# Long convolution: the filter sums and the small spectrum move from Pool to VectorE, and the work around them is put in another order

**Profiler page.** The page is one execution under the profiler, slowest core; times in us unless marked ns, Lnnn a source line. Parts: engine busy times, 40 slices in busy tenths (PEclk is TensorE's granted clock), DMA queues, the critical chain, the costliest instruction groups (busy, mean ns, idle before and its releaser), DMA issues. The chain is left out here.

```text
span 5614.9 us, 72727 instructions
## 1 busy us (share of the span) xinstructions
PE 4748.8 (85%) x30112; PEld 3497.2 (62%) x30112; DVE 2472.5 (44%) x3567; ACT 880.9 (16%) x1548; POOL 466.8 (8%) x400
## 2 busy tenths in 40 slices
PE   5999799827888758999989899687777689999897
PEld 3655488716778735777755555376666457777554
DVE  6573577675776633222200133456666332222002
ACT  2000266622222202000000200011111020000001
POOL 0000100000000001112100000022222011111000
PEclk7999899958999979999999999788888899999998
DMA  4453100010000011111021122200000211110210
GB/s 155 147 178 114 32 7 5 12 54 6 0 0 0 3 52 60 41 41 37 30 75 31 52 71 71 89 33 26 34 9 26 98 64 37 37 37 31 74 41 34
DMA packets 220360, 272.99 MB, mean 49 GB/s; under 512 B 17472, under 2 KB 175529, under 8 KB 219082
## 3 DMA queue, kind: packets, MB, share of 16 engines
q1 hardware_dynamic: 206538, 207.39, 11.5%
q10 hardware_dynamic: 13408, 54.41, 2.4%
q0 software_dynamic: 288, 9.44, 0.4%
HBM read 216.56 MB, written 51.51 MB: 48 GB/s over the span
## 5 line engine op out<-in xcount | busy, mean ns | idle before, releaser
L443 PE MATMUL acc<-arena 128*128 128x384 f32 x5088 | 1665.3, 490 | 120.1 <-DMA arena<-in_ffn_w 41.6
L443 PEld LDWEIGHTS acc<-arena 128*128 128x128 f32 x5088 | 973.8, 192 | 799.5 <-issue 139.4
L640 PE MATMUL acc<-arena 128*128 128x288 f32 x4928 | 1204.9, 408 | 38.4 <-ACT arena L336 24.5
L640 PEld LDWEIGHTS acc<-arena 128*128 128x128 f32 x4928 | 941.2, 191 | 302.5 <-issue 38.3
L545 DVE SCALAR_TENSOR_TENSOR arena<-acc,arena 128x128 f32<-128x128 f32 (+3 forms) x96 | 47.5, 515 | 820.3 <-PE acc L443 820.3
L2104 PE MATMUL acc<-arena 128*128 128x256 f32 x1280 | 296.0, 394 | 95.1 <-DVE arena L2307 92.5
L2104 PEld LDWEIGHTS acc<-arena 128*128 128x128 f32 x1280 | 252.2, 198 | 136.7 <-DVE arena L2307 95.3
L1466 PE MATMUL acc<-arena 64*64 64x128 f32 (+1 forms) x3456 | 187.7, 248 | 71.4 <-DVE arena L1668 40.8
L272 DVE SCALAR_TENSOR_TENSOR arena<-arena 128x512 f32<-128x512 f32 x336 | 237.6, 748 | 13.7 <-issue 0.5
L1076 DVE TENSOR_REDUCE arena<-acc 128x1 f32<-128x1280 f32 (+1 forms) x144 | 195.5, 1358 | 101.8 <-PE acc L1002 94.6
L323 ACT ACTIVATE arena<-arena 128x1152 f32<-128x1152 f32 x40 | 46.0, 1161 | 1203.8 <-PEq L400 728.2
(11 more groups left out here) (308 smaller groups left out, 5512.9 us busy)
## 6 DMA issues: line engine op xcount, KB each, us to landing
arena<-in_ffn_w SPq DMA_DIRECT2D x44, 1024.0 KB, 5.3
arena<-in_ada_w SPq DMA_DIRECT2D x20, 2048.0 KB, 10.2
arena<-in_ffn_w SPq DMA_DIRECT2D x16, 1408.0 KB, 7.1
scratch_z_d<-arena ACTq DMA_DIRECT2D x24, 576.0 KB, 2.8
arena<-scratch_z_d SPq DMA_DIRECT2D x12, 1152.0 KB, 6.9
arena<-in_hy_w_in SPq DMA_DIRECT2D x24, 512.0 KB, 3.7
arena<-in_ab_w_in SPq DMA_DIRECT2D x22, 512.0 KB, 4.2
scratch_x_d<-arena POOLq DMA_DIRECT2D x2, 4608.0 KB, 17.8
```

Source lines behind the costliest of these rows:

```text
L443: last = pe.matmul(k.bank(tc, TC), slab[j][:, kt, :], src(kt)[:, tc * TC:(tc + 1) * TC], start=(kt == 0), stop=(kt == n_k - 1))
L640: last = pe.matmul(acc(w, m)[:, s, :], left[:, kt, :], right[:, kt, s * TS:(s + 1) * TS], start=(kt == 0), stop=(kt == 3))
```

**Timings so far.**

- time of the program, median of 3 runs: 5625.49 us (5624.23 to 5628.31)
- the profiled execution, its own time: 5616.66 us
- its span, first to last instruction: 5614.9 us
- granted TensorE clock, mean of the span: 0.922
- busy in the span: PE, DVE, ACT, POOL: 4748.8, 2472.5, 880.9, 466.8 us
- `stage_hyena`, from 3647.5 to 4400 us: 752.5 us
- busy in it: PE, DVE, ACT, POOL: 557.25, 488.27, 101.16, 163.96 us

**Reference program.**

```python
def _bidir_long_conv(u, h_fwd, h_bwd, bias):
    L = u.shape[1]
    kern = jnp.concatenate([h_fwd, jnp.zeros((1, h_fwd.shape[1]), h_fwd.dtype), h_bwd[:0:-1]], axis=0)
    uf32 = u.astype(jnp.float32)
    uf = jnp.fft.rfft(uf32, n=2 * L, axis=1)
    kf = jnp.fft.rfft(kern, axis=0)
    y = jnp.fft.irfft(uf * kf[None], n=2 * L, axis=1)[:, :L]
    return (y + uf32 * bias.astype(jnp.float32)).astype(u.dtype)
...
    filt = _hyena_filters(L, lp)
    u = x1 * _bidir_long_conv(v, filt[:, 0, 0], filt[:, 0, 1], lp['bias'][0])
    u = x2 * _bidir_long_conv(u, filt[:, 1, 0], filt[:, 1, 1], lp['bias'][1])
```

**Modification.** Pool has no part in `stage_hyena` any more. ScalarE copies both groups of sums of each half whole into `hl[f]` (one buffer for each half), and VectorE's `responses` now makes all of `resp[f]` in six passes. It stands behind `back` instead of ahead of it. The two products of the short spectrum are VectorE's too. The bias is added in the filter's first tap (a matmul with one row, `unit` by `biasr`), so that the gate is one multiplication for each of the two blocks of channels, straight out of PSUM. `ws` now has sums in partitions 0 to 63 and differences in 64 to 127, so each FL step is a pair of matmuls on the two halves of the rows, into two different banks. P1 moves behind FL3, and P3 behind I1. In the stage before, `raw` is loaded for both orders on both halves (two loads of twice the size) and Pool makes `ws` in four passes of 64 partitions instead of two of 128.

```diff
             def filt(x, j):
...
+                a, b = claim(f"{x}FL{j}")
+                for n, t in enumerate((2 * j, 2 * j + 1)):
+                    to = slice(n * Q, (n + 1) * Q)
+                    if t:
+                        pe.matmul(a[:, to], hd[half(0), every4(t)], ws[half(0), o, c], start=True, stop=True)
+                        last = pe.matmul(b[:, to], hd[half(1), every4(t)], ws[half(1), o, c], start=True, stop=True)
+                    else:
+                        first_taps(x, a[:, to], b[:, to], 0)
...
+            def first_taps(x, s, d, n):
+
+                o, c = x % 2, chans(x // 2)
+                pe.matmul(d, hx[:, n + 1, :], ws[:, o, c], start=True, stop=True)
+                pe.matmul(s, hx[:, n, :], ws[:, o, c], start=True, stop=False)
+                return pe.matmul(s, unit[64 * o:64 * o + 1, :], biasr[64 * o:64 * o + 1, c],
+                                 start=False, stop=True)
...
             def responses(x, f):
-                a, _ = banks(f"{x}H{f}A")
+
                 dve.wait_ge(act_s.sem, act_s.at(f"{x}H{f}A"))
-                if (x, f) != (0, 0):
-                    dve.wait_ge(pool_s.sem, pool_s.at(f"{x}l0" if f else f"{x - 1}l1"))
-                tt(hl[:, 0, :], a, och, ALU.add)
-                tt(hl[:, 2, :], a, och, ALU.subtract).then_inc(dve_s.sem, 1)
+                near, odd, far, turned = (hl[f][:, n, :] for n in range(4))
+                tt(hs[f][:, 0, :], near, far, ALU.add)
+                tt(hs[f][:, 1, :], near, far, ALU.subtract)
+                dve.drain()
+                tt(resp[f][:, 0:5:4, :], two(hs[f][:, 0, :]), two(odd), ALU.add)
...
-                spectrum(x, 0)
-                product(x, 0)
-                if nxt:
-                    responses(nxt, 0)
-                back(x, 0)
-                spectrum(x, 1)
-                product(x, 1)
-                if nxt:
-                    responses(nxt, 1)
-                back(x, 1)
...
+                for f in range(2):
+                    spectrum(x, f)
+                    product(x, f)
+                    back(x, f)
+                    if nxt and f == 0:
+                        responses(nxt, 0)
                 if nxt:
                     responses(nxt, 1)
...
+                for m in range(QT):
+                    p = jobs.index(f"{x}I{m}") % 4
+                    dve.wait_ge(pe_s.sem, pe_s.at(f"{x}I{m}"))
+                    by_token = g[:, m, NP_:T].rearrange("p (b r) -> p b r", r=4)
+                    tt(by_token, k.psum[:, 1024 * p:1024 * p + 1024].rearrange("p (r b) -> p b r", r=4), by_token, ALU.mult).then_inc(dve_s.sem, 1)
```

More of the change, by code:

```diff
@@ L1934, in _ @@
             dve.memset(hx, 0.0)
+            dve.memset(unit, 0.0)
+            dve.drain()
+            dve.memset(unit[:, 0:1], 1.0)
             dve.wait_ge(copied, 1)
             for n, tile in ((0, hd[:, NP_:NP_ + 509:4]), (2, hd[:, 0:NP_])):
[L1937 to L1941, removed]
+                for r in range(2):
+                    h = slice(64 * r, 64 * r + 64)
+                    dve.tensor_copy(hx[h, n + r, 1:128], tile[h, 1:128])
+                    dve.tensor_scalar(hx[h, n + r, 0:1], tile[h, 0:1], 0.5, None, ALU.mult)
+                    dve.tensor_scalar(hx[h, n + 1 - r, 0:1], tile[h, 0:1], 0.5, None, ALU.mult)
 class Marks:
@@ L1962, in stage_hyena @@
     two = lambda t: t.rearrange("p (c n) -> p c n", c=2)
-    hl = k.tiles(HL0, 4, 512)
+    hl = [k.tiles(HL0 + 2048 * f, 4, 512) for f in range(2)]
+    hs = [k.tiles(AB0 + 1024 * f, 2, 512) for f in range(2)]
     resp = [k.tiles(RH0 + 2048 * f, 8, Q) for f in range(2)]
@@ L1986, in filter_marks, with response_marks @@
         dve_n.append(f"{x}w{j}")
+    def response_marks(x):
+        for f in range(2):
+            jobs.extend([f"{x}H{f}B", f"{x}H{f}A"])
+            act_n.extend([f"{x}H{f}B", f"{x}H{f}A"])
     for j in range(4):
         filter_marks(0, j)
[L1990 to L1994, removed]
+    response_marks(0)
+    dve_n.extend(["0h0", "0h1"])
     for x in range(N):
         nxt = x + 1 if x + 1 < N else None
+        for j in range(2 if nxt else 0):
+            filter_marks(nxt, j)
+        jobs.extend([f"{x}T0", f"{x}T1"])
+        act_n.extend([f"{x}T0", f"{x}T1"])
+        for j in range(2, 4 if nxt else 2):
+            filter_marks(nxt, j)
         jobs.append(f"{x}P1")
@@ L2131, in _ @@
                 u, nxt = source(x), x + 1 if x + 1 < N else None
[L2132 to L2142, removed]
                 if nxt:
@@ L2148, in _ @@
                     if o:
-                        pe.wait_ge(dve_s.sem, dve_s.at(f"{x - 1}e{2 * m + 1}"))
+                        pe.wait_ge(dve_s.sem, dve_s.at(f"{x - 1}e{m}"))
+                    else:
+                        pe.wait_ge(v_in, 16 * (i + 1))
                     for t in range(8):
@@ L2175, in _ @@
                         respond(nxt, f)
[L2176 to L2182, removed]
                 pe.wait_ge(dve_s.sem, dve_s.at(f"{x}z1"))
@@ L2190, in _ @@
                                                  it[:, c, r, f, :], start=(n == 0), stop=(n == 3))
-                        last.then_inc(pe_s.sem, 1)
+                    last.then_inc(pe_s.sem, 1)
+                a, _ = claim(f"{x}P3")
+                pe.wait_ge(dve_s.sem, dve_s.at(f"{x}pa"))
+                for m in range(QT):
+                    for c in range(2):
+                        last = pe.matmul(a[:, m * 128:(m + 1) * 128], pa[:, c, m * 128:(m + 1) * 128], ptab[:, 2 + c, :],
+                                         start=(c == 0), stop=(c == 1))
+                last.then_inc(pe_s.sem, 1)
         @block.scalar
@@ L2347, in _ @@
                 i, o = divmod(x, 2)
-                u, g, nxt = source(x), gate(x), x + 1 if x + 1 < N else None
-                bias = lambda m: k.col("hbias", 8 * o + i * QT + m)
+                g, nxt = gate(x), x + 1 if x + 1 < N else None
+                if nxt:
+                    for j in range(4):
+                        windows(nxt, j)
                 a, b = banks(f"{x}P1")
```

182 lines of the change are left out of this document (71 added, 111 removed).

**Effect.** The kernel now needs 2.7% less time.

The changed kernel takes 5477.12 us (median of 4 runs, 5468.38 to 5480.74); the kernel before, timed between them on the same chip, 5626.9. The ratio is 0.973, with a 95% interval of 0.9713 to 0.9747. The forecast was 5484.

What follows compares the result with a forecast made beforehand. It took one chain through a round as the bound, TensorE waiting for VectorE's second `spectrum` and end of `back`. Savings 131.2 + 9 + 3 - 2 = 141 us off 5625.5 gave 5484 us; 8-in-10 range 5460 to 5518.

Steps and rivals of the forecast that it cites:

- shorter wait ahead of H1B: TensorE's wait for the second `spectrum`: idle 7.45 us instead of 13.2, so 5.8 us less per round.
- between H1B's start and I's: Stretch of a round in which VectorE does its second half, free of Pool: 8.6 us less per round.
- I's clock: The 64 matmuls of I at 14.08 us instead of 16.15 after a shorter gap: 2.1 us less per round.
- behind I: From I's end to the next first `spectrum` (P3, filter steps, T, P1, U): 2.7 us less per round.
- seven intervals: First to last `spectrum` of the stage: 636.7 us becomes 505.5, six rounds of 72.8 and one of 68.7; 131.2 less.
- The stage before: Pool makes `ws` in four passes instead of two: between nothing and 5.7 us more, taken as 2.
- The rule on PSUM: Skill rule that emptying PSUM can limit packed filter steps: up to 1 us lost per round, 7 in the sum; not adopted.
- The pairs don't run side by side: Rival: seven filter pairs cost 0.44 us more each, 28 us in all, giving 5512 us; chance 0.13.
- The short gap costs the clock: Rival: the wait ahead of I leaves I at 16.15 us, 14.5 more in seven rounds, 5499 us; chance 0.09.
- Pool isn't what slows VectorE: Rival: passes of `back` and `responses` stay twice as long, a round is 83.3 us, total 5555; chance 0.03.
- the clock stays low: Rival: TensorE's work now at clock 1.00 runs at 0.50, a round some 131 us, total about 5890; chance 0.02.
- Neither gap does: Rival: no gap costs the clock, H1 takes 10.52 us, 13.5 us less in all, 5471 us; chance 0.08.

Runs made afterwards that it cites:

- before_order_alone: The kernel before, Pool and all, with only `back` moved ahead of `responses` in both halves; 5515.97 us, ratio 0.9795.
- sums_ahead: The changed kernel with the first half's sums ahead of `back` again, the second half's left behind it; 5509.57 us, ratio 0.979.
- pairs_undone: The changed kernel with both matmuls of each filter pair on the same 64 rows, the filter's differences left out; 5504.29 us, ratio 0.9777.
- pool_beside: The changed kernel with 16 added Pool passes of 384 per round whose result nobody reads; 5534.04 us, ratio 0.9835.
- h1_kept_warm: The changed kernel with 15 unread matmuls in TensorE's wait ahead of H1B; 5485.7 us, ratio 0.9755.
- sums_behind_both: The changed kernel with both `responses` behind both halves of the spectrum; 5441.97 us, ratio 0.9664.

**Why the prediction was right.**

The chain of the round was right step by step, and 5484 was 7 us too high. Its round, term by term:

| term of a round, us | forecast | measured | from |
|---|---|---|---|
| shorter wait ahead of H1B | 5.8 | 5.9 | H1B at 32.2, now 26.2 |
| between H1B's start and I's | 8.6 | 8.6 | 23.4, now 14.8 |
| I's clock | 2.1 | 2.1 | 16.15, now 14.08 |
| behind I | 2.7 | 2.9 | 20.3, now 17.4 |

And the stage, each as forecast and measured: seven intervals 131.2 and 135.3 less (636.67, now 4209.79 - 3708.44 = 501.35); ahead of the first `spectrum` 9 and 10.7 less (59.8, now 49.1); the end 3 and 3.6 less (55.2, now 51.6).

**What was mis-sized.**
- The stage before was put at 2 us more and became 1.7 less (3609.2 to 3659.3, 50.1 us, against 51.8). Pool, which waits for the load that is now doubled, starts 5.0 us later in that stage (3627.84 against 3609.36, with the stage itself starting 13.5 us later), and only its last pass meets a pass of VectorE that it stretches. Before, two of VectorE's passes were stretched, now one: it takes 0.75 + 2.0 us beside a Pool pass of 2.34. The Trainium skill, SBUF — State Buffer, section Who interferes with whom, says that whichever of the two engines is first holds the shared port for its whole instruction; this row agrees: Pool's pass started 0.2 us ahead of VectorE's, which ended 0.6 behind it. The up to 5.7 us that the rule threatened did not come, since it prices only passes that meet.
- The last interval was put at 68.7 us and took 66.7. The 1.1 us for T0's wait for the gate did not come: T follows P3 in it with no idle time.
- Ahead of the first `spectrum`, H of the first filter took 20.99 us, not the 22.43 of the earlier trace rows: the clock was already up when it started (below).
- The rule on PSUM (the Trainium skill, TensorEngine Tiling (Array Packing), section PSUM Bottleneck) would, by the prediction, have cost up to 1 us a round, though its own two figures, 5.5 and 5.3, differ by 0.2. No round shows it: the batches of VectorE's passes behind the filter steps start after a wait for TensorE or ScalarE, a pass takes 0.62 us (four in 2.48) and not 0.69, and the 2.9 us behind I are more than forecast. TensorE waited for such passes twice, both ahead of the first `spectrum`: 1.63 us ahead of the first filter's H, where it had been 1.38 before, and 0.89 us ahead of FL2.

**Which part gave it.** The prediction counted by places, and the runs add what each edit is worth. By the medians, against 5626.9, the order alone (both halves) gives 111 us (before_order_alone), and the whole change 150. What the rest of the change gives without the new order was not run; sums_ahead, 117 us, keeps the new order in the second half. The chain of a round shows where each part works:

| us of a round | before | before_order_alone | sums_ahead | changed |
|---|---|---|---|---|
| H1B starts at | 32.2 | 23.7 | 31.3 | 26.2 |
| from H1B's start to I's | 23.4 | 17.0 | 14.8 | 14.8 |
| I | 16.15 | 14.08 | 14.08 | 14.08 |
| behind I | 20.3 | 20.3 | 17.4 | 17.4 |

With the first half's sums left ahead of `back`, Pool's absence and the rest bring H1B only 0.9 us forward: the passes of `back` are shorter, but `responses` is six passes and no longer two. So 5.0 of the 5.9 us ahead of H1B come from the place of the first half's sums. Of the 8.6 between H1B and I the order alone gives 6.4, and it gives all of I's clock. The forecast rests these first terms on passes "free of Pool" as well as on the order, and that was needed less than it says: with the new order a round reaches I at 41 us with the Pool passes of before or without them. Of the 39 us by which the changed kernel beats before_order_alone, the pairs are worth 27 (pairs_undone); the other 12, which hold the moved P1 and P3, the gate and Pool's absence, were not taken apart, and are hardly more than the 11 us that one measurement tells apart.

**The rivals.** "The pairs don't run side by side" was priced at 28 us, and pairs_undone shows 27. "The short gap costs the clock" fell for the changed kernel: the seven gaps of 1.17 to 2.67 us left I at 14.08. It isn't refuted in general, since in pool_beside I took 15.77 behind a gap of 2.48 us. "Pool isn't what slows VectorE" fell with pool_beside, "the clock stays low" with the rows of U and I. "Neither gap does" was built wrongly: it took 1.9 us a round off the time for a faster H1, though by the prediction's own chain I starts at VectorE's end. h1_kept_warm shows that price to be nothing, or below nothing.

**What to carry to other kernels.**

When two engines share a chain, write down for each start which of them is late, and price only what is late: a step of the engine that would wait anyway can be stretched, moved in or slowed for nothing, and the same matmuls that keep the clock up are worth 2.6 us ahead of a step on the path and less than nothing ahead of one that is not. What an edit is worth depends on what else is in place, so check that a run takes back the whole edit: here one that took back half of the new order cost 32 us, while the order by itself had given 111. And look once more at the place to which work is moved: here the moved sums still stood ahead of the second `spectrum`, and moving them one place further gave another 35 us.

**What the runs showed of the hardware.**

- **The clock and the gaps ahead of I.** In the changed kernel, sums_ahead, pairs_undone and before_order_alone TensorE idled 1.17 to 2.90 us ahead of I in each of the first seven rounds, and I's 64 records took 14.08 us. In sums_behind_both and h1_kept_warm it idled 4.12 or 4.13 us, and they took 15.69 to 16.71. But the length of the gap alone doesn't decide, as pool_beside shows:

```profile
3746.48 16.90 PE L2196 MATMUL acc<-arena 128*128 128x256 f32 x64 [3.11 <-DVE arena L2336]
...
3829.19 14.08 PE L2196 MATMUL acc<-arena 128*128 128x256 f32 x64 [3.49 <-DVE arena L2336]
...
3909.05 15.77 PE L2196 MATMUL acc<-arena 128*128 128x256 f32 x64 [2.48 <-DVE arena L2336]
```

  Nor does it for H1: behind the same 7.28 us of idleness H1 took 12.08 to 13.58 us in the rounds of the changed kernel. What decides between them stays open.
- **Pairs and the clock.** In the first filter the clock starts low. Single 64-row matmuls left it at 0.50 for 17 us though TensorE was busy; the paired ones lifted it, as the timeline of the changed kernel shows:

```profile
3666.08 0.63 PE L2100 MATMUL acc<-arena 64*128 64x256 f32 x1
3666.09 0.63 PE L2101 MATMUL acc<-arena 64*128 64x256 f32 x1
...
3667.26 0.38 PE L2100 MATMUL acc<-arena 64*128 64x256 f32 x1
3667.26 0.38 PE L2101 MATMUL acc<-arena 64*128 64x256 f32 x1
...
3669.73 20.99 PE L2119 MATMUL acc<-arena 128*128 128x256 f32 x96 [1.63 <-DVE arena L2269]
```

  In pairs_undone, with the same first tap but the matmuls one after another, the clock stayed at 0.50 until behind the start of H, which took longer:

```profile
3665.61 23.22 PE L2119 MATMUL acc<-arena 128*128 128x256 f32 x96 [1.38 <-DVE arena L2269]
```

- **Strided PSUM.** VectorE's gate reads PSUM with a stride at the plain price, 1.22 us for 1024, where the strided pass over SBUF alone took 1.105 for 512.
- **Pool beside PSUM reads.** Pool stretched only VectorE's passes from SBUF to SBUF. `spectrum`, which reads one operand from PSUM, took its 1.21 us in pool_beside with Pool at work from 3800.87 to 3815.21.
- **One row.** A matmul with a single row (L2111) takes 0.69 us as two records; one with 128 rows and the same columns takes 0.59, and 0.70 behind a change of shape.
